# A decoder step on one core: the attention bias row is made early in the feature stage and spread by a copy within DRAM

### What is the reference?

```python
def head_bias(dist, rel_bias):
    b = rel_bias[t5_bucket(dist)].astype(jnp.float32)
    b = jnp.moveaxis(b, -1, 0)
    return b.reshape((ATT_KV_HEADS, GQA) + dist.shape)

# in attn_prompt, for each block of 128 queries and 256 keys
dist = qi + ATT_BLOCK - kj
s = jnp.einsum('bnqkgd,bnjkd->bnkgqj', qb, kk) * (HEAD_DIM ** -0.5) + head_bias(dist, rel_bias)
```

### What was edited?

The 32 x 8 table is loaded with the first small loads, and the matmul that makes the bias row runs just after the first transposes, into a free part of bank 7; VectorE copies it to `brow`. SyncE stores the row once into a new DRAM tensor `bias_r` (8 x 384). Behind the weight loads of the conv tiles it issues one copy from DRAM to DRAM, `bias_r` into `bias_d`, each row 128 times. The four skewed loads of `biasS` are issued behind four of the attention tiles' weight loads. The late matmul, ScalarE's copy and the late store with its wait are gone.

```diff
+        bias_r = dram("bias_r", AH, 3 * P)
...
+                sp.dma_start(relb[0:32, :], I["rel_bias"]).then_inc(S("small"), 16)
...
                 for u in range(2):
                     load_w(0, u, D_Q + u * P)
+                sp.wait_ge(S("brow"), 1)
+                sp.dma_start(bias_r, brow[0:AH]).then_inc(S("bias_row"), 16)
                 with sp.Fori(1, FT_DN // 2) as n:
                     for u in range(2):
                         load_w(n, u, D_Q + (2 * n + u) * P)
+                sp.wait_ge(S("bias_row"), 16)
+                sp.dma_start(bias_d, bm(bias_r, P)).then_inc(S("bias_out"), 16)
                 sp.dma_start(kc, I["cache_k"][0].rearrange("b t h d -> t b (h d)")).then_inc(L("kc"), 16)
-                sp.dma_start(relb[0:32, :], I["rel_bias"]).then_inc(L("kc"), 16)
...
                 for e in range(4):
                     load_w(6 + e // 2, e % 2, ATTENTION[e] * P)
+
+                sp.wait_ge(S("bias_out"), 16)
+
+                skew = bias_d.rearrange("h p m -> h (p m)")[:, P - 1:P - 1 + P * (3 * P - 1)].rearrange("h (p m) -> p h m", m=3 * P - 1)
+                for g in range(2):
+                    for a in range(2):
+                        sp.dma_start(biasS[:, 4 * g + 2 * a:4 * g + 2 * a + 2], skew[:, 4 * g + a:4 * g + a + 3:2, 0:2 * P]).then_inc(L("biasS"), 16)
...
-                sp.wait_ge(S("brow"), 1)
-                sp.dma_start(bias_d, bm(brow[0:AH], P)).then_inc(S("bias_out"), 16)
-                sp.wait_ge(S("bias_out"), 16)
-                (the four skewed loads, as above)
                 sp.wait_ge(S("S1"), 1)
...
+                nc.vector.tensor_copy(brow[0:AH], bank(7)[0:AH, P:4 * P]).then_inc(S("brow"), 1)
...
-                nc.scalar.activation(brow[0:AH], bank(6)[0:AH, 0:3 * P], ACT.Copy).then_inc(S("brow"), 1)
...
+                nc.tensor.matmul(bank(7)[0:AH, P:4 * P], relb[0:33, :], cst[0:33, C_HOT:C_HOT + 3 * P], start=True, stop=True).then_inc(S("st_psum"), 1)
...
-                features(7, 0, True, (last_keys, cached_keys, bias_rows))
+                features(7, 0, True, (last_keys, cached_keys))
```

More of the change, by code:

```diff
@@ L457, in weights_low @@
                     nc.vector.tensor_tensor(wfL[:, u], wf[:, u], wfH[:, u].bitcast(F32), ALU.subtract).then_inc(S(f"wfL{u}"), 1)
+                nc.vector.memset(relb[32:33, :], -BIG).then_inc(S("relb"), 1)
                 v.wait_ge(S("gains"), 96)
@@ L539, in chain @@
                     v.wait_ge(S("dve_decode"), tick[0])
-                chain(nc.vector.memset(relb[32:33, :], -BIG))
-                v.wait_ge(L("kc"), 16 * (3 + DEC))
-                nc.vector.tensor_copy(relr[0:33], bm(relb[0:33], DEC)).then_inc(S("relr"), 1)
+                v.wait_ge(L("kc"), 16 * (2 + DEC))
+                v.wait_ge(S("small"), 48)
+                v.wait_ge(S("relb"), 1)
+                nc.vector.tensor_copy(relr[0:33], bm(relb[0:33], DEC))
                 nc.vector.tensor_copy(sinkB.rearrange("p (g a f) -> p g a f", g=2, a=2), sinkN.rearrange("p (g f a) -> p g a f", g=2, a=2))
@@ L725, in _ @@
                 weights_high(8, 0)
-                act.wait_ge(S("bias_ps"), 1)
-                nc.scalar.activation(brow[0:AH], bank(6)[0:AH, 0:3 * P], ACT.Copy).then_inc(S("brow"), 1)
                 act.wait_ge(S("bg"), 32)
@@ L773, in _ @@
                 project(4, 0)
-                pe.wait_ge(S("small"), 32)
+                pe.wait_ge(S("small"), 48)
+                pe.wait_ge(S("relb"), 1)
+                pe.wait_ge(S("cst"), 16)
                 pe.wait_ge(S("tok_out1"), 4)
@@ L778, in _ @@
                     nc.tensor.transpose(bank(6)[:, 24 * f:24 * f + 24], strow[0:24, f * P:(f + 1) * P], ident[0:24, 0:24])
-                nc.tensor.transpose(bank(7)[:, 0:48], cwrow[0:48, :], ident[0:48, 0:48]).then_inc(S("st_psum"), 1)
+                nc.tensor.transpose(bank(7)[:, 0:48], cwrow[0:48, :], ident[0:48, 0:48])
+                nc.tensor.matmul(bank(7)[0:AH, P:4 * P], relb[0:33, :], cst[0:33, C_HOT:C_HOT + 3 * P], start=True, stop=True).then_inc(S("st_psum"), 1)
                 pe.wait_ge(S("hnL0"), 5)
@@ L857, in cached_keys @@
                     pe.wait_ge(S("krow"), 2)
-                    pe.wait_ge(L("kc"), 16 * (3 + DEC))
+                    pe.wait_ge(L("kc"), 16 * (2 + DEC))
                     for b in range(DEC):
@@ L861, in cached_keys, with state_products @@
                     mm.then_inc(S("kcT_ps"), 1)
-                def bias_rows():
+                def state_products():
                     pe.wait_ge(S("kcT"), 1)
-                    pe.wait_ge(S("relr"), 1)
-                    nc.tensor.matmul(bank(6)[0:AH, 0:3 * P], relb[0:33, :], cst[0:33, C_HOT:C_HOT + 3 * P], start=True, stop=True).then_inc(S("bias_ps"), 1)
-                def state_products():
                     pe.wait_ge(S("kqS"), 1)
@@ L874, in turn_decode @@
                 def turn_decode():
-                    pe.wait_ge(S("brow"), 1)
                     pe.wait_ge(S("o_dn"), 1)
```

### What does the profiler show before the change?

The page is one execution under the profiler, slowest core; times in us unless marked ns, Lnnn a source line. Parts: engine busy times, 40 slices in busy tenths (PEclk is TensorE's granted clock), DMA queues, the critical chain, the costliest instruction groups (busy, mean ns, idle before and its releaser), DMA issues. The chain is left out here.

```text
span 1310.5 us, 23308 instructions
## 1 busy us (share of the span) xinstructions
PE 1211.2 (92%) x8623; PEld 913.4 (70%) x8623; DVE 761.4 (58%) x1366; ACT 580.9 (44%) x1048; POOL 196.0 (15%) x270
## 2 busy tenths in 40 slices
PE   5999999994899999999999868799999999999996
PEld 4568999994566776767767635567776667656885
DVE  2323555451746648658567328577777677765564
ACT  3322223420433443444344312677777677774332
POOL 1000000001011211211112000222332223210110
PEclk9999999997998999999999988899999999999999
DMA  6212325325520320311302129489999999962651
GB/s 211 83 54 66 97 84 150 101 62 104 179 71 2 101 84 16 100 52 48 100 7 77 49 68 384 167 303 364 379 362 383 367 378 365 356 238 99 222 180 65
DMA packets 92075, 215.51 MB, mean 164 GB/s; under 512 B 14955, under 2 KB 57659, under 8 KB 79086
## 3 DMA queue, kind: packets, MB, share of 16 engines
q1 hardware_dynamic: 74206, 171.91, 38.1%
q10 hardware_dynamic: 8320, 26.07, 5.4%
q0 software_dynamic: 9504, 16.93, 3.4%
HBM read 183.33 MB, written 45.68 MB: 175 GB/s over the span
## 5 line engine op out<-in xcount | busy, mean ns | idle before, releaser
L1829 DVE SCALAR_TENSOR_TENSOR expert_parts<-expert_weights,lasting,expert_parts 128x512 fp32r<-128x512 f32 x264 | 181.7, 747 | 47.1 <-ACT expert_parts L1821 30.3
L795 PE MATMUL psum<-split_parts 128*128 128x344 f32 x1224 | 196.6, 321 | 0.0
L1773 PE MATMUL psum<-expert_parts,row_parts 128*128 128x512 f32 x792 | 192.5, 399 | 4.2 <-DVE row_parts L1802 3.8
L795 PEld LDWEIGHTS psum<-split_parts 128*128 128x128 f32 x1224 | 193.8, 188 | 1.1 <-issue 0.6
L1821 ACT ACTIVATE expert_parts<-expert_weights,lasting 128x512 fp32r<-128x512 f32 x264 | 173.1, 713 | 29.0 <-DMA expert_weights<-in_w_up 16.4
L1773 PEld LDWEIGHTS psum<-expert_parts,row_parts 128*128 128x128 f32 x792 | 148.5, 191 | 35.8 <-DVE row_parts L1802 4.0
L1791 PE MATMUL psum<-expert_weights,experts 128*128 128x512 f32 x264 | 119.2, 594 | 3.6 <-DMA expert_weights<-in_w_down 2.5
L1445 PE MATMUL psum<-mix 128*128 128x512 f32 x256 | 121.1, 618 | 0.7 <-ACT mix L1311 0.7
L1496 PEld LDWEIGHTS psum<-mix 64*64 64x64 f32 x2560 | 85.4, 135 | 41.8 <-issue 41.5
L1496 PE MATMUL psum<-mix 64*64 64x64 f32 x2560 | 96.4, 222 | 14.6 <-DVE mix L1148 8.6
L1006 POOL TENSOR_TENSOR mix<-mix,lasting 128x8 f32<-128x8 f32 (+2 forms) x33 | 44.0, 1343 | 318.1 <-DVE mix L1104 243.3
(11 more groups left out here) (393 smaller groups left out, 1745.3 us busy)
## 6 DMA issues: line engine op xcount, KB each, us to landing
expert_weights<-in_w_gate SPq DMA_DIRECT2D x33, 1024.0 KB, 10.2
expert_weights<-in_w_up SPq DMA_DIRECT2D x33, 1024.0 KB, 22.0
expert_weights<-in_w_down SPq DMA_DIRECT2D x33, 1024.0 KB, 15.5
project<-in_w_in SPq DMA_DIRECT2D x18, 512.0 KB, 5.0
expert_weights<-ye_d SPq DMA_DIRECT2D x16, 512.0 KB, 5.8
conv_out_d<-project ACTq DMA_DIRECT2D x12, 512.0 KB, 3.1
mix<-conv_out_d SPq DMA_DIRECT2D x8, 768.0 KB, 7.5
until_mixed<-in_x_prompt SPq DMA_DIRECT2D x8, 512.0 KB, 4.9
```

The costliest lines, as they stand in the source:

```text
L795: mm = nc.tensor.matmul(thirds(u)[:, b], w[:, u, k, :], x[:, k, b * TB:(b + 1) * TB], start=(i == 0 and k == 0), stop=(i == 2 and k == KD ...
L1773: mm = nc.tensor.matmul(bank(2 + s.v), x[s.v][:, k, :], w[:, k], start=(k == 0 and i == 0), stop=(k == KD - 1 and i == 2))
L1829: mm = nc.vector.scalar_tensor_tensor(wguL[:, k].rearrange("p (i n) -> p i n", i=2), wgu[s.u][:, :, k], g_ffn[:, k:k + 1], wguH[:, k].bitc ...
```

### How fast was the old version?

| what | value |
|---|---|
| time, median of 3 | 1307.28 us (1307.05 to 1309.15) |
| profiled execution: its own time, its span | 1312.34 us, 1310.5 us |
| TensorE (PE) busy | 1211.2 us, 92% |
| VectorE (DVE) busy | 761.4 us, 58% |
| ScalarE (ACT) busy | 580.9 us, 44% |
| GpSimd (POOL) busy | 196.0 us, 15% |
| mean DMA rate | 164 GB/s |

### What was predicted before the run?

The prediction took one DMA, the 128-fold bias store, to bound the end of the feature stage. A mix stage 14.1 us earlier plus 1.5 us made about 15.5 us less: forecast 1292 us, range 1287.5 to 1298.

### Did it help?

Faster: a run takes 1.0% less time than it did.

| | median | runs | range |
|---|---|---|---|
| before | 1309.15 us | 19 | 1303.36 to 1320.23 |
| after | 1294.65 us | 19 | 1289.58 to 1306.89 |

The ratio is 0.9897, 95% interval 0.9874 to 0.992: the change makes the kernel 1.0% faster, some 13.5 us by the ratio (14.5 us between the medians; 8 thousandths at the least).

A forecast was written before the change was run, and what follows sets the result against it.

The forecast's parts named there:

- The main step: End of feature stage: without SyncE's 33.4 us wait for the bias store, the mix stage starts 14.1 us earlier.
- The step on the cost: Behind the conv tiles: the copy delays the attention tiles' weights, but some 20 us are free and it needs less.
- the way to a slower kernel: Copy within DRAM takes twice the old store's 33.4 us, attention weights some 45 us late, about 1336 us; slower 0.04.
- One term of the sum: Start of mix stage: skewed loads off its first loads, and perhaps a higher clock; 1.5 us for both.

### Why was the prediction right?

**The main step held: the end of the feature stage was bound by one DMA.** The prediction read that all engines stood at the barrier because SyncE waited 33.4 us for the 128-fold bias store to land, and that without it ScalarE's last emptying of PSUM would set the end, 14.1 us earlier. Measured: TensorE's wait at the barrier fell from 17.54 to 2.88 us, and the next stage started 13.90 us earlier. In the timed runs the median went from 1309.15 to 1294.65 us (forecast 1292, range 1287.5 to 1298), ratio 0.9897 (0.9874 to 0.992).

**The step on the cost held, with a margin smaller than it looked.** The prediction let the spread go ahead of the attention tiles' weights in the same queue, since some 20 us of delay were free by its reading and a copy within DRAM should need less. The weights were issued 6.1 us later (222.35 against 216.22) and TensorE did not wait: it was busy for 12.00 of 12.00 us in each window from 216 to 252 us. That this hangs on the copy's pace was shown by the same early place with the store straight from 8 neighbouring partitions: 1309.97 us, ratio 1.0014. There the store held SyncE's queue until 240 us, ScalarE waited 22.9 us for the weights, and TensorE's 15.04 us of waiting ate the gain. By that run about 16.6 us of delay were free, not 20: the first of the weights were issued 29.60 us later than before the change (245.82 against 216.22) and took 2.0 us longer to land (9.2 against 7.2), and TensorE waited 15.04 of these 31.6 us. The prediction named this as the way to a slower kernel, at twice the old store's time; a store of the old length already made it a draw.

**One term of the sum was wrong: 1.5 us for a freer start of the mix stage and a higher clock; it measured nothing.** The prediction counted it because 1 MB of skewed loads ran against the mix stage's first loads, where TensorE waited 1.50 us for the conv rows, and because a shorter pause might leave a higher clock. In the profiled execution after the change that wait was gone, and the granted clock in the first 2 us of the mix stage was 1.00 instead of 0.50 (the lower level, 1.2 GHz). Yet from the first matmul of the mix stage to the first 64 x 64 matmul it took 19.25 us before and 19.40 us after. TensorE was not what this stretch hung on: VectorE's first biased addition started 4.19 us after that first matmul before the change and 4.18 us after it, and the matmul that had waited for the rows now waits 1.04 us for this addition. Nor were the skewed loads alone what had held up the conv rows: issued again just before the mix stage, they left the landing of the conv rows at 5.0 us (7.7 before the change, 5.2 after) and the stretch at 19.24 us. The wait was read off TensorE's line without asking whether the next engine in the chain had been waiting for that matmul.

**What the prediction left open is the main cause: of the change's three parts, the source of the spread alone brings the whole gain.** The copy within DRAM alone, at the old, late place and with the row made late, gave 1293.46 us, ratio 0.9882 (0.9849 to 0.9916), as much as the whole change: row store and copy took 10.6 us instead of 33.4 and were over by 295 us, before ScalarE's end at 306.5. So the early place, which the forecast was worked out for, was not needed. Making the row early without it gave some of it, since the store then only starts 7.0 us earlier and takes as long: 1304.05 us, ratio 0.994 (0.9918 to 0.9962). Issuing the store early without it gave nothing (1.0014).

**And the old store was slow because its eight source rows lay in neighbouring partitions.** With the rows in partitions 0, 4, ... 28, and the store otherwise as and where it was, it landed in 8.9 us instead of 33.4, at 201 instead of 50 GB/s with a like share of the DMA engines (0.53 and 0.44), and the kernel took 1295.86 us, ratio 0.9884 (0.986 to 0.9908). This agrees with the Trainium skill, SBUF — State Buffer, section "Door 1: The DMA port swizzle", by which partitions 0 to 7 reach two of 16 ports and 0, 4, ... 28 reach eight. Other spacings were not tried, so what exactly the neighbours share is not shown by these runs.

### What carries over to other kernels?

When a stage ends on the landing of a store, look at the rate of that DMA before moving it: here 50 GB/s at 0.44 of the engines, against 200 GB/s at 0.53 for the same bytes from DRAM or from rows four partitions apart, decided 14 us. Moving a slow DMA earlier can move the wait to whatever is issued behind it: here that gave the gain back in full (1309.97 us). A wait that a change removes counts only if the engine that comes after it was itself waiting; follow the chain one engine further before adding it to the sum.

### What was unexpected of the hardware?

- Eight neighbouring partitions as the source of a 1,536 KB store gave 47 to 50 GB/s (1.57 MB in 33.4 us), eight partitions four apart about 200 GB/s, at shares of 0.44 and 0.53 of the DMA engines.
- A queue with a slow DMA at its head holds not only the transfers behind it but the engine that issues them: a 4 KB load took SyncE 23.14 us to issue behind the slow store, and 3.87 us behind the copy within DRAM, against 0.42 us before. What a program order puts behind such a load, waits included, starts late too. A 512 KB store of ScalarE's own queue was slow beside it as well, 21.6 us to landing against 5.4.
- The mix stage's time differed between executions by up to 11.8 us, nearly as much as this gain. From the start of its first biased addition to that of its last it took 375.2 us in the profiled execution after the change, at a mean granted clock of 0.96, and 363.4 us at 1.00 in that of the same kernel with only the skewed loads put last; in the one before the change it was 369.6 us at 0.98. VectorE was busy for the same 235.1 to 235.2 us in all three. The 19 executions of the changed kernel, too, go from 1289.58 us at a mean clock of 0.979 to 1306.89 us at 0.966.
